# Hybrid decoder block on eight cores: the beta times 1-beta product moved from GpSimd to VectorE

**Profiler page.** One profiled execution on the slowest core, in us unless ns is written; L12 is line 12 of the kernel. 1 busy time (PEld: TensorE's weight loads), 2 busy tenths in 40 slices (PEclk: granted clock), 3 DMA queues, 4 the chain that ended last, 5 costly groups with the idle time before them and its releaser, 6 DMA issues.

```text
span 2028.6 us, 30166 instructions; the slowest of 8 cores (1997.7 to 2028.6 us)
## 1 busy us (share of the span) xinstructions
PE 1374.3 (68%) x8044; PEld 604.6 (30%) x8044; DVE 1289.8 (64%) x2435; ACT 1061.8 (52%) x1881; POOL 402.6 (20%) x388
## 2 busy tenths in 40 slices
PE   0058787878835473567787745777777278895898
PEld 0013333333313131222333322333333123342343
DVE  4446665766665676666989857788998678332122
ACT  0213333333256467667685676776857769324432
POOL 1000001010012332223343222333322224000000
PEclk9969988999857585788999867998999599997899
DMA  9408877777358986588769744566896257563244
GB/s 159 87 21 109 112 102 94 136 128 132 63 136 140 169 162 117 104 151 154 153 148 212 153 79 86 133 143 141 168 209 149 60 115 150 156 199 108 88 146 146
DMA packets 430997, 264.57 MB, mean 130 GB/s; under 512 B 363440, under 2 KB 397232, under 8 KB 429104
## 3 DMA queue, kind: packets, MB, share of 16 engines
q1 hardware_dynamic: 406912, 202.86, 46.8%
q0 software_dynamic: 19312, 43.00, 14.3%
q10 hardware_dynamic: 4608, 16.78, 3.5%
HBM read 209.08 MB, written 35.65 MB: 121 GB/s over the span
## 4 chain that ended last, share of the span: by engine, by line
PE 29%; DVE 26%; DMA 16%; ACT 14%; issue 12%; SPq 2%; DVEq 1%; ACTq 0%; POOL 0%; POOLq 0%
PE ps L367 29%; DMA s_BIGB<-s_BIGB 11%; ACT s_BIGB L587 11%; DVE s_BIGB L789 10%; DVE s_BIGB L974 6%; ACT L587 2%; DVE s_BIGA L789 2%; DVE s_BIGB L798 2%; DVE s_BIGA L793 2%; DVE s_st L804 1%; DMA s_BIGB<-xr 1%; DMA s_BIGB<-pos 1%; SPq L1182 1%; DMA out<-s_BIGA 1%; DMA s_BIGA<-s_BIGB 1%
## 5 line engine op out<-in xcount | busy, mean ns | idle before, releaser
L587 ACT ACTIVATE s_BIGB<-ps 128x512 f32<-128x512 f32 (+4 forms) x1105 | 681.8, 689 | 328.0 <-PE ps L367 201.6
L367 PE MATMUL ps<-s_BIGA 128*128 128x512 bf16 (+1 forms) x2688 | 645.6, 393 | 45.2 <-DVE s_BIGA L793 23.1
L974 DVE TENSOR_TENSOR_SCAN s_BIGB<-s_BIGB 128x257 bf16<-128x257 f32 (+1 forms) x576 | 408.4, 752 | 249.6 <-ACT s_BIGB L587 232.6
L367 PE MATMUL ps<-s_BIGA,s_BIGB 128*128 128x512 bf16 x1472 | 376.7, 415 | 205.0 <-DVE s_BIGA L793 119.3
L1111 POOL TENSOR_TENSOR s_BIGB<-s_BIGB 128x512 bf16<-128x512 bf16 (+1 forms) x288 | 347.2, 1206 | 796.1 <-ACT s_BIGB L587 795.9
L789 DVE TENSOR_TENSOR s_BIGB<-s_BIGB 128x512 bf16<-128x512 bf16 (+3 forms) x678 | 384.4, 606 | 5.6
L367 PEld LDWEIGHTS ps<-s_BIGA 128*128 128x128 bf16 x2688 | 255.7, 101 | 346.6 <-issue 88.6
L367 PEld LDWEIGHTS ps<-s_BIGA,s_BIGB 128*128 128x128 bf16 x1472 | 148.7, 104 | 402.4 <-issue 268.7
L367 PE MATMUL ps<-s_BIGB,s_VV 128*64 128x128 bf16 x2176 | 129.6, 244 | 157.7 <-DMA s_BIGB<-s_BIGB 115.4
L367 PE MATMUL ps<-s_KT,s_sqT 64*128 64x512 bf16 (+1 forms) x576 | 122.4, 416 | 141.8 <-ACT s_BIGB L587 132.6
L789 DVE TENSOR_TENSOR s_BIGB<-ps,s_BIGB 128x256 f32<-128x256 f32 (+2 forms) x176 | 89.2, 541 | 178.5 <-PE ps L367 172.0
(11 more groups left out here) (72 smaller groups left out, 769.7 us busy)
## 6 DMA issues: line engine op xcount, KB each, us to landing
s_BIGA<-wbf SPq DMA_DIRECT2D x184, 512.0 KB, 4.0
wbf<-wsrc POOLq DMA_DIRECT2D x52, 512.0 KB, 7.4
s_BIGB<-xr ACTq DMA_DIRECT2D x32, 512.0 KB, 4.3
s_BIGB<-xt POOLq DMA_DIRECT2D x16, 512.0 KB, 9.7
s_BIGA<-xt SPq DMA_DIRECT2D x32, 256.0 KB, 5.1
out<-s_BIGA SPq DMA_DIRECT2D x32, 256.0 KB, 3.6
s_BIGA<-win POOLq DMA_DIRECT2D x7, 1024.0 KB, 38.1
s_BIGB<-s_BIGB SPq DMA_TRANSPOSE x320, 3.5
```

The lines of the kernel that those rows point to most:

```text
L367: return pe.matmul(out, lhsT, rhs, start=start, stop=stop, skip_group_check=True)
L587: t_.up(act.activation(out=out, in_=in_, func=func, **kw), *name)
L974: t_.up(dve.tensor_tensor_scan(out=RUN[u % 2][:, hh, 0:n + 1], data0=o[:, 0, hh, 0:n + 1], data1=o[:, 1, hh, 0:n + 1], initial=first, op0= ...
```

**Timings so far.**

- time, median of 3 runs: 2015.93 us (2005.98 to 2050.27)
- profiled execution, its own time: 2030.12 us
- its span on the slowest core: 2028.6 us (cores 1997.7 to 2028.6)
- PE busy: 1374.3 us (68%)
- VectorE (DVE) busy: 1289.8 us (64%)
- ScalarE (ACT) busy: 1061.8 us (52%)
- Pool busy: 402.6 us (20%)
- chain that ended last: PE 29%, DVE 26%, DMA 16%, ACT 14%, issue 12%

**Reference program.**

```python
# 1. x += W_out( concat[ retention heads | stick-breaking heads ] )( RMSNorm(x) )
# 2. x += cross-attention (4 heads, QK-norm, softmax) into 256 memory tokens
# 3. x += squared-ReLU MLP (hidden 4*D_MODEL)
# BATCH 4, SEQ 4096, D_MODEL 1024, 8 stick-breaking heads of 64
def stick_breaking_attention(q, k, v):
    ...
    def block(args):                       # one block of 128 queries
        qi, start = args
        z = jnp.einsum('bhqd,bhkd->bhqk', qi, kf) * scale
        qpos = start + jnp.arange(Q_BLOCK)
        mask = kpos[None, :] < qpos[:, None]
        log_beta = jax.nn.log_sigmoid(z)
        log_one_minus = jnp.where(mask, jax.nn.log_sigmoid(-z), 0.0)
        tail = lax.cumsum(log_one_minus, axis=3, reverse=True) - log_one_minus
        w = jnp.where(mask, jnp.exp(log_beta + tail), 0.0)
        return jnp.einsum('bhqk,bhkd->bhqd', w, vf)
```

**Patch.** Pool no longer does the product. VectorE does it in `products`, after its scans of the next unit and ahead of the two weight products, and waits for its own result. ScalarE, before it writes an OMB buffer again, waits for VectorE's product of two units earlier and not for Pool's. Pool keeps the DMA that converts the weights, issued after the beta of every third unit.

```diff
@@ scalar_program, sigmoids(u)
             if u >= 2:
                 act.wait_ge(dve_done, at['scan', u - 2])
-                act.wait_ge(pool_done, at['g', u - 2])
+                act.wait_ge(dve_done, at['g', u - 2])
@@ vector_program
         def products(u):
             t, pr, i, j, nb, s0 = UNITS[u]
             n = nb * 64
-            dve.wait_ge(pool_done, at['g', u])
-            dve.wait_ge(dve_done, at['scan', u])
+            dve.wait_ge(act_done, at['beta', u])
+            w = WQK[u % 4][:, 0:nb * 256].rearrange("p (h b two c) -> p h b two c", h=2, two=2, c=64)[:, :, :, 1, :]
+            o = OMB[u % 2][:, 0, :, 1:1 + nb * 64].rearrange("p h (b c) -> p h b c", c=64)
+            tt(w, w, o, ALU.mult, 'g', u)
+            dve.wait_ge(dve_done, at['g', u])
             for hh in range(2):
@@ gpsimd_program
         for u in range(N_UNITS):
-            t, pr, i, j, nb, s0 = UNITS[u]
-            pool.wait_ge(act_done, at['beta', u])
-            w = WQK[u % 4][:, 0:nb * 256].rearrange("p (h b two c) -> p h b two c", h=2, two=2, c=64)[:, :, :, 1, :]
-            o = OMB[u % 2][:, 0, :, 1:1 + nb * 64].rearrange("p h (b c) -> p h b c", c=64)
-            t_.up(pool.tensor_tensor(out=w, in0=w, in1=o, op=ALU.mult), 'g', u)
             if u % 3 == 0 and cast < N_CHUNKS:
+                pool.wait_ge(act_done, at['beta', u])
                 round_chunk(CAST_ORDER[cast])
                 cast += 1
```

**After the run.** New time over old: 1.0324, so slower.

The changed kernel took 2074.68 us (median of 4 runs, 2069.57 to 2093.2) beside 2016.11 us for the kernel before. The ratio is 1.0324, with a 95% interval from 1.0232 to 1.0416: slower by about 59 us in the medians. Some executions run in a slower state, with a lower granted clock on one die or both; the times here are medians of all runs, while ratios and intervals come from the fast runs alone, so that two medians need not divide to the ratio exactly. The profiled execution took 2079.58 us, its span on the slowest core was 2077.9 us.

The account below looks back on a forecast made before the run. ScalarE, fed by TensorE, VectorE and transposes, was taken to share the sweep's limit. With 24 us lost to tighter coupling, part of VectorE's 32 us and steadier products given back, the sum was +14 us: 2030 us, range 1980 to 2080.

Parts of the forecast that it names:

- VectorE's work would stay level: In the sweep, VectorE's sum is nearly level: about 205 us added by the new products and own wait, 173 us removed.
- The relief from Pool's silence: In the sweep, without Pool's products VectorE's 512 weight products give back 130 us and its 512 scans 43 us.
- That Pool slows VectorE beside it: In the sweep, a weight-product pair takes 1.58 us beside Pool's product against 0.73, two scans up to 2.19 against 1.40.
- The term for level work: In the sweep, only part of VectorE's 32 us comes through, with shorter, steadier products given back elsewhere.
- the coupling: In the sweep, sigmoids wait for a product behind VectorE's scans: loop 3.4 us against 3.10, some 80 units lose 24 us.
- That units filled by VectorE's other work would not feel the wait: In the sweep, units bound by TensorE or by fills don't feel the 3.4 us loop; some 80 of 288 do.
- The strongest way to the other side, 1963 us,: Sweep units with residual additions are the limit; 150 save 0.35 us net, giving 1963 us; faster by over 2%: 0.16.

**Why the prediction missed.**

The main cause of the 3.2% is the place of the new product in VectorE's order: behind the scans of the next unit. Moved ahead of those scans, with every instruction kept, the kernel took 2008.38 us, 0.991 of the kernel before, where it had 1.032. From that place come costs of two kinds. ScalarE may not write a 1-beta buffer again until VectorE has finished the next unit's scans and the product: with a constant tile as the product's second factor, so that this wait could be dropped, the ratio fell from 1.032 to 1.012. The rest of the place's cost showed when that product with the constant factor was moved ahead of the scans: the ratio fell from 1.012 to 0.987, and the waits for the DMA transposes of the weights from 202 to 158 us. That the weights come later is my reading of this second step and not shown; in the changed kernel itself these waits are only 64 us, against 186 us before.

One part of the loss does not hang on the place. In 48 of the 287 units VectorE also does a residual addition, behind the output projection or the cross-attention. In most of them it had no idle time, and the product came on top: from one unit's scans to the next's 4.34 us in place of 3.58 us (medians), 27 us in all of the 56 us that the sweep lost. With the product ahead of the scans these units still took 28 us more than before, with the product left out 3 us.

Point by point:

- **The forecast was 2030 us (1980 to 2080), a rise of 14 us; measured were 2074.68 us, a rise of 59 us.** The direction held and the time lay within the range, near its upper end. The size was off by four times, and slower by over 2% had been given a chance of only 0.30.
- **VectorE's work would stay level.** Right in the sum. Its busy time over the whole span went from 1289.8 to 1298.1 us. The new product took 0.666 us where 0.65 us was estimated, and VectorE's wait for its result 27.7 us where 25 us was. The relief from Pool's silence was 144 us and not 173 us: with the new product left out, weight products took 409 ns (0.38 us forecast) and scans 735 ns (0.70 us forecast).
- **That Pool slows VectorE beside it.** Right: with the product left out and Pool quiet, weight products fell from 641 to 409 ns and scans from 784 to 735 ns, and the kernel took 0.966 of the time before. The Trainium skill (SBUF — State Buffer, section "SBUF: two separate sides") says that a VectorE instruction with two SBUF inputs and a GpSimd instruction that reads SBUF take turns at a shared port pair, and the loser blocks. The trace agrees in kind: two weight products took 0.73 us alone and 1.58 us beside Pool's.
- **The term for level work was the first failed step.** Level busy time was summed to a small net relief: of the 14 us of the forecast 24 were the coupling, so the rest came to about -10 us, and no row stood behind that offset. Without ScalarE's wait the changed order still cost 1.2%, about 25 us. Leaving the product out gave 3.4%, and the product behind the scans took 4.6%, ahead of them 2.1%. Equal busy time was taken for equal time. But relief came only where Pool's product had run beside VectorE's weight products or scans, while in most of the 48 units with such a residual addition the pair of weight products took 0.73 us already before and VectorE did not wait, so that the added 0.67 us counted in full.
- **The coupling was seen, but mis-sized: the second failed step.** The mechanism was stated as it turned out, a loop of sigmoids, scans, product and hand-overs of 3.4 us against 3.10 us for a unit; the trace after shows units of 3.34 us with a gap of 0.49 us. But only 80 of 288 units were let lose 0.3 us, 24 us in all. ScalarE waited for the product 152 times, 239 us in all, mostly in place of other waits, and that wait costs about 2.0% or 40 us by the run with the constant factor. The trace shows where: 166 of 287 units grew by over 0.1 us, and the 186 without a fill on VectorE took 34 us more in all, against 9 us once ScalarE's wait was dropped. That units filled by VectorE's other work would not feel the wait held for the 48: their median was 4.34 us with it and without it. In the kernel before, with nothing moved, a wait of ScalarE for a weight product behind the next scans cost 5.6% by itself.
- **The strongest way to the other side, 1963 us,** had the units with residual additions save about 0.6 us each, with a product of 0.45 us. The product took 0.67 us, and the 48 units with a residual addition behind the output projection or the cross-attention grew, by 0.76 us in the median; the 33 with the MLP's shrank by 0.08 us. Time was to be gained elsewhere: with the product ahead of the scans the kernel gained 0.9%, and the 186 units without a fill on VectorE took 26 us less than before.
- **What is left open.** The wait's own cost is 2.0% with the product behind the scans; with the product ahead, a wait for a weight product behind the scans costs about 1.1%, and the wait for the product itself nothing that the intervals show (0.991 with it, 0.987 without). How the remaining 2.5% of the place's cost divide between later transposes and VectorE's own wait (27.6 us) was not separated. Nor was it separated, in the run without the product, how much came from the quiet Pool and how much from the waits for Pool that it drops, though no wait for Pool shows before. The runs with a constant factor compute other weights; that this changes no time was not tested by itself.

The Trainium skill (VectorE: DVE Perf Modes, section "Mode 2×_1P — pack two bf16 into one 32-bit read") asks for 16-bit tensors throughout for the double rate. The trace agrees in direction: 0.666 us for 512 elements with an f32 factor, 0.409 us for 512 in bf16 alone, a factor of 1.6.

**What to carry to other kernels.**

When work moves to an engine that runs in a fixed order, ask which buffer it releases and what stands ahead of it there: a release put behind the next unit's main work takes a step of lead from the engine that fills the buffer. Put such work before the engine's main wait, where it fills idle time; here the same product was 4.2% dearer behind that wait than ahead of it. Level busy time is no argument for level time: ask in which units the work is added and in which it is taken away, and look first at those in which the engine never waits.

**What the runs showed of the hardware.**

Pool's product beside VectorE was dearer than its share of the profile's page suggested. Pool was 20% busy and no wait for it showed in the sweep, but with its product left out the kernel took 3.4% less. It shows only in the means of VectorE's rows: 641 against 409 ns for the same weight product, 784 against 735 ns for the same scan.
